# Separate gathers of expert rows u and v: u by pair, v by token with 32-column products, gelu once a tile

## The chip, the cores and the metric

The kernel runs on one core of a Trainium2 chip, as one program. The metric is device time in microseconds from the start to the end of an execution, as the median of several executions; lower is better. Engines are named as in the profile: PE (TensorE products; PEld its weight loads), DVE (VectorE), ACT (ScalarE), POOL (GpSimd, which issues the indirect gathers) and SP (SyncE, which issues the plain transfers). All data is float32.

## The reference

Two transformer blocks follow each other on 256 tokens of width 1024, beside 256 context tokens in the first one. Most of the work is projections, attention, pooling and convolution branches, none of which the change touches. What it touches is the expert layer (PEER), which runs three times: in layer 0 for the main tokens (`peer00`), in layer 0 for the context (`peer01`) and in layer 1 for the main tokens (`peer10`).

```python
def chunk(xc):                                   # 128 tokens
    q = (xc @ w_q).reshape(128, 8, 2, 128)       # 8 heads
    s = einsum('thid,hikd->thik', q, sub_keys)   # 128 keys in each half
    s1, i1 = top_k(s[:, :, 0], 16); s2, i2 = top_k(s[:, :, 1], 16)
    cand = s1[..., :, None] + s2[..., None, :]   # 256 candidates
    top_s, pos = top_k(cand, 16)
    eidx = take(i1 * 128 + i2, pos)              # one of 16384 experts
    gate = softmax(top_s)
    hid = gelu(einsum('td,thkd->thk', xc, u_emb[eidx]))
    return einsum('thk,thkd->td', gate * hid, v_emb[eidx])
```

So each token picks 8 x 16 = 128 experts, and for each of them one row of 1024 numbers of u and one of v is fetched. For 256 tokens that is 268 MB in each of the three layers.

## The kernel before

The 256 tokens of a PEER stage are two tiles of 128 tokens, a token on each partition. A stage first turns x (16 transposes), forms the queries from four weight chunks of 2 MB (`queries(c)`, L1168; chunk c waits for its load) and the scores of a head with its keys (`scores(step)`, L1180). There are 16 steps: step = 8 x tile + head. PE does `queries(0)`, `scores(0)` and `queries(1)` to `queries(3)` in this order, and only then goes on to the loop over the steps.

DVE turns scores into experts: `route_dve` (L1242 to L1277) finds the best 16 of 128 twice, the best 16 of their 256 sums, and from these the expert numbers ("experts") and the gates. It is a generator of ten pieces, and the routing of step + 1 is threaded between the dots of the running step, a piece after each.

A *pair* here is one (head, k): one expert for each of the tile's 128 tokens. For each of the 16 pairs of a step the engines do this:

- POOL issues one indirect gather (L1334): on each partition the token's expert row of `uv`, u and v side by side, 8 KB, so 1 MB a gather, into one of the eight slots of `ring`. It waits until PE has summed the pair that had the slot (`"sum", e - RING`), and behind the sixteenth gather of a step it waits until that gather has landed ("fetched"), because the index buffer of the step is used again.
- DVE forms the dot of the u half with x (L1300, the row called CUSTOM_DVE_ANT_0; x was copied into PSUM, L1289). The result is one number for each token.
- ACT forms gelu of these 128 numbers in four operations on one column (L1222 to L1225).
- DVE spreads gelu x gate on a diagonal 128 x 128 matrix (L1309).
- PE multiplies the diagonal by the v half, 2 x 512 columns, and sums over all 128 pairs of a tile in PSUM (L1200). The trace has two records for each such float32 product, so four for a pair.

After the last pair of a tile DVE scales the sum and adds it to h (L1319, L1324). Every order is written out by hand: each engine has a program of its own, in which an instruction waits for counts of other engines' finished operations, and everything behind a waiting instruction waits too. While `peer01` runs, `together` lays a part of layer 1's projections for the context beside it ("ahead": L1069, L1078 on PE and the operations near L1120 on DVE), in eight turns by slots; the loop's slots are counted by `yield`. The other two stages have nothing beside them.

## Time and profile before

| what | value |
|---|---|
| median of 3 executions | 4519.16 us (4517.67 to 4519.98) |
| the profiled execution, its own time | 4520.76 us |
| its span in the profile | 4519.5 us |
| busy: PE, DVE, ACT, POOL | 3599.4, 2209.3, 1248.7, 834.0 us |
| gather queue (q0) | 805.36 MB, 43.7% of 16 engines' span |
| chain that ended last, by engine | PE 52%, DMA 29%, DVE 11% |
| largest entry of that chain | transfers `big<-in_uv` 22% |

The profile is that of one execution. "Busy" is the time in which an engine had an instruction running, and PE's is not the same as PE at its peak, since products are pipelined. The chain is followed back from the last instruction, at each step to what released it; its shares tell which work set the end, averaged over stages that have different limits. That is why the windows of the PEER stages are read apart from the rest. A span is some 1.3 us shorter than the execution's own time.

### The profile page before, as it was taken

What the parts mean: (1) busy time and instruction counts of PE and PEld (TensorE: products, weight loads), DVE (VectorE), ACT (ScalarE), POOL (GpSimd) and SP (SyncE); (2) the same over time, 40 slices, a digit from 0 to 9 for tenths busy, and PEclk for the clock granted to TensorE, in tenths of its full rate; (3) what the DMA queues carried; (4) which work ended last, traced back from release to release, by engine and by line L of the source; (5) the groups of instructions that cost most, each with busy time, mean ns of one, the idle gap of its engine ahead of it and who ended that gap; (6) DMA issues with size and microseconds to landing.
All of it is one profiled execution on the core that took longest, in us unless ns stands there. A gap on an engine that the chain in (4) does not pass through costs nothing.

```text
span 4519.5 us, 30080 instructions
## 1 busy us (share of the span) xinstructions
PE 3599.4 (80%) x9346; PEld 1688.1 (37%) x9346; DVE 2209.3 (49%) x4937; ACT 1248.7 (28%) x3913; POOL 834.0 (18%) x872
## 2 busy tenths in 40 slices
PE   7799998878777777679898897777777777787786
PEld 1144444544422222254444443343522222234343
DVE  0101520462577777536777775333377777622132
ACT  0010000331244444324444442021244444411111
POOL 0000100000233333213233332000133333300000
PEclk9899999989999999889999998988899899998898
DMA  7712222022689898869999997212689898942322
GB/s 268 264 56 75 56 75 79 21 75 74 274 363 384 361 382 364 341 224 385 401 401 389 404 392 271 93 63 94 238 365 384 362 382 363 380 157 75 115 80 93
DMA packets 283753, 1087.17 MB, mean 241 GB/s; under 512 B 17180, under 2 KB 73500, under 8 KB 184256
## 3 DMA queue, kind: packets, MB, share of 16 engines
q0 software_dynamic: 110592, 805.36, 43.7%
q1 hardware_dynamic: 169672, 274.65, 17.6%
q10 hardware_dynamic: 3328, 5.24, 0.3%
q8 instruction: 73, 1.20, 0.1%
q14 instruction: 88, 0.72, 0.0%
HBM read 1078.79 MB, written 6.40 MB: 240 GB/s over the span
## 4 chain that ended last, share of the span: by engine, by line
PE 52%; DMA 29%; DVE 11%; issue 3%; POOL 2%; ACT 1%; SPq 1%; DVEq 0%; POOLq 0%; ACTq 0%
DMA big<-in_uv,smallu 22%; PE ps L221 18%; PE ps L1200 13%; PE ps L477 6%; PE ps L415 4%; PE ps L1168 3%; DVE tmp L1300 3%; DMA w<-in_w_in 2%; DMA w<-in_w_mod 2%; PE ps L1069 2%; PE ps L489 2%; DMA w<-in_peer_wq 2%; POOL big L1334 2%; DVE xT L1309 1%; PE ps L1078 1%
## 5 line engine op out<-in xcount | busy, mean ns | idle before, releaser
L1200 PE MATMUL ps<-big,xT 128*128 128x512 f32 x3072 | 1534.3, 637 | 441.0 <-DVE xT L1309 439.6
L1300 DVE CUSTOM_DVE_ANT_0 tmp<-big,ps 128x1024 f32<-128x1024 f32 x768 | 934.5, 1217 | 507.8 <-DMA big<-in_uv,smallu 504.9
L1200 PEld LDWEIGHTS ps<-big,xT 128*128 128x128 f32 x3072 | 582.1, 200 | 1302.9 <-DVE xT L1309 770.7
L1334 POOL DMA_INDIRECT big<-in_uv,smallu x768 | 727.7, 948 | 1646.0 <-PE ps L1200 1097.7
L221 PE MATMUL ps<-w,xT 128*128 128x512 f32 x1600 | 697.6, 598 | 31.7 <-DMA w<-in_w_in 26.4
L1222 ACT ACTIVATE xT<-xT 128x1 f32<-128x1 f32 x768 | 155.7, 203 | 1163.3 <-DVE xT L1300 1156.2
L221 PEld LDWEIGHTS ps<-w,xT 128*128 128x128 f32 x1600 | 306.2, 192 | 418.1 <-issue 410.7
L1309 DVE TENSOR_SCALAR xT<-ident,xT 128x128 f32<-128x128 f32 x768 | 274.6, 363 | 140.0 <-ACT xT L1225 140.0
L1225 ACT ACTIVATE xT<-xT 128x1 f32<-128x1 f32 x768 | 297.2, 387 | 25.7
L477 PE MATMUL ps<-w,xT 128*128 128x512 f32 x576 | 259.1, 612 | 54.4 <-DMA w<-in_w_in 53.2
L1224 ACT ACTIVATE xT<-xT 128x1 f32<-128x1 f32 x768 | 226.1, 294 | 25.1
L1223 ACT ACTIVATE xT<-xT,small 128x1 f32<-128x1 f32 x768 | 226.1, 294 | 24.9
L1168 PE MATMUL ps<-tmp,w 128*128 128x256 f32 x768 | 178.6, 396 | 39.8 <-DMA w<-in_peer_wq 37.7
L221 PE MATMUL ps<-w,small 128*2 128x512 f32 x384 | 169.1, 597 | 31.9 <-DMA w<-in_w_mod 31.0
L477 PEld LDWEIGHTS ps<-w,xT 128*128 128x128 f32 x576 | 112.5, 197 | 197.8 <-issue 189.3
L1168 PEld LDWEIGHTS ps<-tmp,w 128*128 128x128 f32 x768 | 152.8, 200 | 64.4 <-DMA w<-in_peer_wq 38.9
L415 PE MATMUL ps<-xT,w 128*128 128x512 f32 x384 | 165.1, 592 | 0.7 <-ACT big L393 0.7
L231 PE MATMUL ps<-ident,merged 128*128 128x128 f32 x208 | 43.0, 395 | 122.4 <-DVE merged L282 49.3
L1069 PE MATMUL ps<-w,merged 128*128 128x512 f32 x256 | 130.2, 617 | 5.4 <-DVE tmp L1121 4.9
L518 DVE TENSOR_SCALAR tmp<-tmp 128x512 f32<-128x512 f32 x36 | 15.4, 427 | 235.4 <-ACT tmp L508 233.6
L253 ACT ACTIVATE tmp<-h 128x1024 f32<-128x1024 f32 x22 | 23.2, 1056 | 383.6 <-DVE big L332 199.2
L366 POOL TENSOR_TENSOR small<-small 128x32 f32<-128x32 f32 x8 | 43.3, 5415 | 464.2 <-DVE small L356 464.2
(207 smaller groups left out, 2610.2 us busy)
## 6 DMA issues: line engine op xcount, KB each, us to landing
w<-in_w_in SPq DMA_DIRECT2D x48, 2048.0 KB
w<-in_w_mod SPq DMA_DIRECT2D x24, 2048.0 KB
w<-in_w_in SPq DMA_DIRECT2D x48, 512.0 KB
w<-in_peer_wq SPq DMA_DIRECT2D x12, 2048.0 KB
w<-in_w_out SPq DMA_DIRECT2D x8, 2048.0 KB
big<-in_uv,smallu POOLq DMA_INDIRECT x768
bc<-mods SPq DMA_DIRECT2D x20, 512.0 KB, 7.0
w<-in_conv_out_w SPq DMA_DIRECT2D x4, 2048.0 KB
```

Source lines behind the costliest of these rows:

```text
L221: ins = pe.e.matmul(self.ps[0:rows, b, :], lhs(k, tile), self.wk(s, kc)[:, k, :], start=k == 0, stop=k == kc - 1)
L415: ins = pe.e.matmul(self.ps[:, 3 * s + g, 0:n], view[:, k, g, :], self.xT[:, k, 0:n], start=k == 0, stop=k == KC - 1)
L477: ins = pe.e.matmul(self.ps[:, self.gate_bank(n, product, c, i), :], self.lhs(k, tile), self.wk(s)[:, k, :], start=k == 0, stop=k == KC - 1)
L1069: ins = pe.e.matmul(self.ps[:, 6 + i, :], xT[:, k, i * P:(i + 1) * P], proj_w[:, k, :], start=k == 0, stop=k == KC - 1)
L1168: ins = pe.e.matmul(self.ps[:, 5 + i % 3, 0:256], self.wk(c % 2)[:, k, g * P:(g + 1) * P], p["xT"][:, k, :], start=k == 0, stop=k == KC - 1)
L1200: ins = pe.e.matmul(self.ps[:, 2 + half, :], p["diag"][:, e % RING, :], p["ring"][:, e % RING, D + half * BANK:D + (half + 1) * BANK], sta ...
L1223: act.inc(act.x.activation(g1, g1, ACT.Identity, scale=0.044715 * ROOT, bias=self.root_2_pi))
L1224: act.inc(act.x.activation(g2, g1, ACT.Tanh, scale=x))
L1225: act.inc(act.x.activation(wt, g2, ACT.Identity, scale=x, bias=x), name, "gelu", e)
L1300: dve.inc(dve.e.tensor_tensor_reduce(out=p["junk"][k % 2], in0=p["ring"][:, e % RING, 0:D], in1=p["xc"], scale=1.0, scalar=0.0, op0=ALU.mu ...
L1309: dve.inc(dve.e.tensor_scalar(p["diag"][:, e % RING, :], self.ident[:, :], p["wt"][u][:, c:c + 1], p["gates"][u][:, c:c + 1], ALU.mult, AL ...
L1334: ins = pool.e.indirect_dma_start(p["ring"][:, e % RING, :], None, self.d["uv"], bass.IndirectOffsetOnAxis(p["eidx"][step % 2][:, k:k + 1] ...
```

## The change

The table `uv` becomes two tables, u and v, with rows of 4 KB. A gather now moves 128 such rows, 0.5 MB, and there are twice as many (512 in a stage instead of 256). The ring has 16 slots of 4 KB instead of 8 of 8 KB.

u is still gathered by pair. v is gathered by token: the 128 partitions then hold the 128 v rows of one token's experts, so that the sum over experts becomes a product that contracts over partitions. For that the expert numbers of a tile and its weights are turned by PE (`turn_experts`, `turn_weights`) so that a token is a column. `diag` now holds, for each token, a block of 32 columns with the token's weights in one of them and zeros in the others; four tokens that follow each other write to the four 32-partition pieces of the PSUM bank. Gelu is formed once a tile on 128 x 128 numbers instead of once a pair on one column, so the spread (L1309), the four ACT operations and their waits go.

The order of rows in the ring, and so of gathers, is fixed by `peer_order`: the 128 u rows of tile 0, the 128 v rows of tile 0, then the same for tile 1. "fetched" goes: the expert numbers of the two tiles have buffers of their own. The work ahead in `peer01` is laid over 512 slots instead of 256.

```diff
-RING, LAG = 8, 2
+RING, LAG = 16, 2
...
+                 diag=[self.tmp[:, :, :].rearrange("p a b -> p (a b)"), self.bc[:, 1:3, :].rearrange("p a b -> p (a b)")],
...
+    def peer_order(self):
+        return [(kind, P * tile + i) for tile in range(2) for kind in ("u", "v") for i in range(P)]
...
     def peer_pe(self, pe, l, stream):
...
+        def turn_experts(tile):
+            pe.wait_ge(self.dve, name, "experts", 8 * tile + 7)
+            pe.inc(pe.e.transpose(p["turnedE"], p["eidxf"][tile], self.ident[:, :]), name, "experts turned", tile)
+
+        def turn_weights(tile):
+            pe.wait_ge(self.dve, name, "weights", tile)
+            pe.inc(pe.e.transpose(p["turnedW"], p["g2"], self.ident[:, :]), name, "weights turned", tile)
...
-                pe.wait_ge(self.dve, name, "spread", e)
-                for half in range(2):
-                    ins = pe.e.matmul(self.ps[:, 2 + half, :], p["diag"][:, e % RING, :], p["ring"][:, e % RING, D + half * BANK:D + (half + 1) * BANK],
-                                      start=not head and k == LAG, stop=head == PEER_HEADS - 1 and k == TOPK + LAG - 1)
-                pe.inc(ins, name, "sum", e)
+        for at, (kind, e) in enumerate(self.peer_order()):
+            yield at
+            tile, n = e // P, e % P
+            if kind == "u":
+                step = e // TOPK
+                if e % TOPK == 0 and step % PEER_HEADS == 7:
+                    turn_experts(tile)
+                if e % TOPK == 2 and step + 1 < STEPS:
+                    scores(step + 1)
+                continue
+            if n == 0:
+                turn_weights(tile)
+                pe.wait_ge(self.dve, name, "diag", tile)
+                if tile:
+                    pe.wait_ge(self.dve, name, "summed", 0)
+            if n % 4 == 3:
+                m, slots = n // 4, [self.v_slot[e - 3 + j] for j in range(4)]
+                for half in range(2):
+                    for j in range(4):
+                        if not half:
+                            pe.wait_ge(self.gathered[slots[j]], name, "v", e - 3 + j)
+                        ins = pe.e.matmul(self.ps[32 * j:32 * j + 32, 2 + half, :], p["diag"][j // 2][:, (j % 2) * D + 32 * m:(j % 2) * D + 32 * m + 32],
+                                          p["ring"][:, slots[j], half * BANK:(half + 1) * BANK], start=m == 0, stop=m == 31)
+                pe.inc(ins, name, "sum", e // 4)
...
-        dve.inc(dve.x.tensor_tensor(p["eidx"][u], row[:, 0:16], row[:, 16:32], ALU.add), name, "experts", step)
+        dve.inc(dve.x.tensor_tensor(p["eidxf"][tile][:, cols], row[:, 0:16], row[:, 16:32], ALU.add))
+        dve.inc(dve.x.tensor_copy(p["eidx"][tile][:, cols], p["eidxf"][tile][:, cols]), name, "experts", step)
...
+    def gelu_dve(self, dve, name, p, tile):
+        x, g1, g2 = p["hid"][tile], p["g1"], p["g2"]
+        dve.inc(dve.x.tensor_tensor(g1, x, x, ALU.mult))
+        dve.inc(dve.x.tensor_scalar(g1, g1, 0.044715 * ROOT, ROOT, ALU.mult, ALU.add))
+        dve.inc(dve.x.tensor_tensor(g1, g1, x, ALU.mult), name, "inner", tile)
+        dve.inc(dve.x.tensor_tensor(x, x, p["gates"][tile], ALU.mult))
+        dve.wait_ge(self.act, name, "tanh", tile)
+        dve.inc(dve.x.scalar_tensor_tensor(out=g2, in0=g2, scalar=1.0, in1=x, op0=ALU.add, op1=ALU.mult), name, "weights", tile)
+
+    def diag_dve(self, dve, name, p, tile):
+        dve.wait_ge(self.pe, name, "weights turned", tile)
+        if tile:
+            dve.wait_ge(self.pe, name, "sum", 31)
+        for a in range(2):
+            out = p["diag"][a].rearrange("p (j r) -> p j r", j=2)[:, :, 0:D:33]
+            dve.inc(dve.x.tensor_copy(out, p["turnedW"][:, 64 * a:64 * a + 64].rearrange("p (j m) -> p j m", j=2)))
+        dve.mark(name, "diag", tile)
...
     def peer_dve(self, dve, l, stream, ahead=False):
...
+        for at, (kind, e) in enumerate(self.peer_order()):
+            yield at
+            if kind == "v":
+                continue
+            tile, step, k = e // P, e // TOPK, e % TOPK
...
+            if k == 0:
+                if step % PEER_HEADS == 7:
+                    dve.wait_ge(self.pe, name, "experts turned", tile)
+                    dve.inc(dve.x.tensor_copy(p["eidxT"][tile], p["turnedE"]), name, "eidxT", tile)
+                alone(routing)
+                routing = self.route_dve(dve, l, name, p, step + 1) if step + 1 < STEPS else iter(())
+            slot = self.u_slot[e]
+            dve.wait_ge(self.gathered[slot], name, "u", e)
...
+            row = p["ring"][:, slot, :]
+            dve.inc(dve.e.tensor_tensor_reduce(out=row, in0=row, in1=p["xc"], scale=1.0, scalar=0.0, op0=ALU.mult, op1=ALU.add,
+                                               accum_out=p["hid"][tile][:, e % P:e % P + 1]), name, "dot", e)
+            if k >= LAG:
+                next(routing, None)
+            if e % P == P - 1:
+                alone(routing)
+                self.gelu_dve(dve, name, p, tile)
+                self.diag_dve(dve, name, p, tile)
+                if tile:
+                    self.summed_dve(dve, name, p, 0, self.h[:, 2 * stream, :])
+        self.summed_dve(dve, name, p, 1, self.h[:, 2 * stream + 1, :])
...
     def peer_pool(self, pool, l, stream):
...
+        order = self.peer_order()
+        for at, (kind, e) in enumerate(order):
+            tile, n, slot = e // P, e % P, at % RING
+            if at >= RING:
+                before, b = order[at - RING]
+                if before == "u":
+                    pool.wait_ge(self.dve, name, "dot", b)
+                else:
+                    pool.wait_ge(self.pe, name, "sum", b // 4)
+            if kind == "u":
+                if e % TOPK == 0:
+                    pool.wait_ge(self.dve, name, "experts", e // TOPK)
+                table, index = self.d["u"], p["eidx"][tile][:, n:n + 1]
+            else:
+                if n == 0:
+                    pool.wait_ge(self.dve, name, "eidxT", tile)
+                token = 32 * (n % 4) + n // 4
+                table, index = self.d["v"], p["eidxT"][tile][:, token:token + 1]
+            ins = pool.e.indirect_dma_start(p["ring"][:, slot, :], None, table, bass.IndirectOffsetOnAxis(index, 0))
+            self.gathered[slot].inc(ins, name, kind, e)
```

What stands on the engines, at the three places that matter. First POOL in `peer00`, from its first gather on; the names after "waits" are the semaphores of the engines' finished operations (`dve_ops`, `pe_ops`) or of a ring slot (`gathered7`). Before:

```order
L1334 DMA big<-in_uv,smallu 128x2048 [waits dve_ops]
L1334 DMA big<-in_uv,smallu 128x2048 x7
L1334 DMA big<-in_uv,smallu 128x2048 [waits pe_ops] x8
L1334 DMA big<-in_uv,smallu 128x2048 [waits gathered7,pe_ops,dve_ops]
L1334 DMA big<-in_uv,smallu 128x2048 [waits pe_ops] x15
```

Now the same place, from the last two steps of tile 0's u rows to the first v rows:

```order
L1389 DMA big<-in_u,xT 128x1024 [waits dve_ops] x5
L1389 DMA big<-in_u,xT 128x1024 x11
L1389 DMA big<-in_u,xT 128x1024 [waits dve_ops] x4
L1389 DMA big<-in_v,xT 128x1024 [waits dve_ops] x16
L1389 DMA big<-in_v,xT 128x1024 [waits pe_ops]
L1389 DMA big<-in_v,xT 128x1024 x3
```

A u gather waits for DVE (the dot that frees its slot, and at a step's first gather the step's experts, after which eleven gathers find their slot free already); a v gather waits for DVE's dots while u rows hold the slots and then, in fours, for PE. The wait for a landed gather (`gathered7`) is gone.

Second DVE within a step of tile 0, with the last two pieces of routing (L1270 to L1277 before, L1289 to L1295 now) and the dots behind them (each dot is two rows, the second reads the accumulated column). Before:

```order
L1300 ISA tmp,xT<-big,ps 128x1024 [waits gathered3]
L1300 ISA xT 128x1
L1309 TENSOR_SCALAR xT<-ident,xT 128x128 [waits pe_ops,act_ops]
L1270 TENSOR_REDUCE xT<-xT 128x32 [waits dve_ops]
L1271 TENSOR_SCALAR xT<-xT 128x16 [waits dve_ops]
L1274 TENSOR_TENSOR smallu<-xT 128x16 [waits dve_ops]
L1276 RECIPROCAL xT<-xT 128x1 [waits dve_ops,act_ops]
L1277 TENSOR_SCALAR xT<-xT 128x16 [waits dve_ops]
L1300 ISA tmp,xT<-big,ps 128x1024 [waits gathered4]
L1300 ISA xT 128x1
L1309 TENSOR_SCALAR xT<-ident,xT 128x128 [waits pe_ops]
```

Now:

```order
L1357 ISA big,xT<-big,ps 128x1024 [waits gathered11]
L1357 ISA xT 128x1
L1289 TENSOR_REDUCE xT<-xT 128x32 [waits dve_ops]
L1290 TENSOR_SCALAR xT<-xT 128x16 [waits dve_ops]
L1291 TENSOR_TENSOR xT<-xT 128x16 [waits dve_ops]
L1292 CAST xT<-xT 128x16 [waits dve_ops]
L1294 RECIPROCAL xT<-xT 128x1 [waits dve_ops,act_ops]
L1295 TENSOR_SCALAR xT<-xT 128x16 [waits dve_ops]
L1357 ISA big,xT<-big,ps 128x1024 [waits gathered12]
L1357 ISA xT 128x1
L1357 ISA big,xT<-big,ps 128x1024 [waits gathered13]
```

The spread between a dot and a routing piece is gone, a cast has come in, and the dot writes its products over the row in the ring instead of into `tmp`. All routing still stands between u dots; none stands between v rows.

Third PE where tile 0's v sums begin. Before, a pair's two halves follow each other in every step of the stage (the rows behind `queries(3)`; the two rows of L1180 are the scores):

```order
L1168 MATMUL ps<-tmp,w 128x256 x7
L1180 MATMUL ps<-bc,bb 128x128 [waits dve_ops]
L1180 MATMUL ps<-bc,bb 128x128
L1200 MATMUL ps<-big,xT 128x512 [waits dve_ops]
L1200 MATMUL ps<-big,xT 128x512
```

Now the sums stand behind all eight heads' scores (L1191) and the turned weights (L1200 here):

```order
L1191 MATMUL ps<-bc,bb 128x128
L1200 MATMUL ps<-ident,xT 128x128 [waits dve_ops]
L1227 MATMUL ps<-big,tmp 32x512 [waits gathered0,dve_ops]
L1227 MATMUL ps<-big,tmp 32x512 [waits gathered1]
L1227 MATMUL ps<-big,bc 32x512 [waits gathered2]
L1227 MATMUL ps<-big,bc 32x512 [waits gathered3]
L1227 MATMUL ps<-big,tmp 32x512 x2
L1227 MATMUL ps<-big,bc 32x512 x2
L1227 MATMUL ps<-big,tmp 32x512 [waits gathered4]
```

The first products of a group of four tokens wait for one slot each; their second halves wait for nothing further. PE no longer sums while DVE forms dots: it does so after the last u dot of the tile.

## Rows read from the trace of the kernel before

**Rows 1.** Windows of three PEER stretches: engine busy (count), PEclk, DMA share, GB/s

```profile
1225.00:1533.00 308.00, 224.72 (x459) 86.86 (x460) 228.75 (x589) 131.67 (x454) 99.05 (x106) 0.91 0.92 374
2050.00:2770.00 720.00, 640.18 (x1627) 312.52 (x1625) 509.88 (x1288) 296.36 (x1011) 222.30 (x236) 0.95 0.98 390
```

**Rows 2.** Timeline of POOL at a step's end: start, length, operation [idle before <-releaser]

```profile
1441.64 0.94 POOL L1334 DMA_INDIRECT big<-in_uv,smallu  x1 [10.77 <-DMA big<-in_uv,smallu]
1442.88 0.94 POOL L1334 DMA_INDIRECT big<-in_uv,smallu  x1 [0.30 <-issue]
```

**Rows 3.** Timeline of DVE at the same step's end

```profile
1447.38 1.22 DVE L1300 CUSTOM_DVE_ANT_0 tmp<-big,ps 128x1024 f32<-128x1024 f32 x1 [3.51 <-DMA big<-in_uv,smallu]
1450.86 1.22 DVE L1300 CUSTOM_DVE_ANT_0 tmp<-big,ps 128x1024 f32<-128x1024 f32 x1 [2.25 <-DMA big<-in_uv,smallu]
```

**Rows 4.** Timeline of DVE at the start of a tile, eight gathers landed

```profile
1544.13 1.22 DVE L1300 CUSTOM_DVE_ANT_0 tmp<-big,ps 128x1024 f32<-128x1024 f32 x1
1545.50 1.22 DVE L1300 CUSTOM_DVE_ANT_0 tmp<-big,ps 128x1024 f32<-128x1024 f32 x1
1546.64 1.22 DVE L1300 CUSTOM_DVE_ANT_0 tmp<-big,ps 128x1024 f32<-128x1024 f32 x1
1547.79 0.34 DVE L1309 TENSOR_SCALAR xT<-ident,xT 128x128 f32<-128x128 f32 x1
1548.23 0.30 DVE L1235 MAX8 xT<-ps 128x8 f32<-128x128 f32 x1
1549.11 1.21 DVE L1300 CUSTOM_DVE_ANT_0 tmp<-big,ps 128x1024 f32<-128x1024 f32 x1
```

**Rows 5.** Timeline of DVE, nine dots with routing pieces between, none waiting for DMA

```profile
1190.14 1.21 DVE L1300 CUSTOM_DVE_ANT_0 tmp<-big,ps 128x1024 f32<-128x1024 f32 x1
1191.28 0.34 DVE L1309 TENSOR_SCALAR xT<-ident,xT 128x128 f32<-128x128 f32 x1
1191.65 0.29 DVE L1239 MAX8 xT<-xT 128x8 f32<-128x128 f32 x1
...
1212.25 1.21 DVE L1300 CUSTOM_DVE_ANT_0 tmp<-big,ps 128x1024 f32<-128x1024 f32 x1
```

**Rows 6.** Windows: gathers alone (8 KB rows), then weight loads alone (2 KB rows)

```profile
1413.00:1432.00 19.00, 16.58 (x34) 5.94 (x32) 17.63 (x47) 8.80 (x30) 7.54 (x8) 0.95 1.01 423
4.00:17.00 13.00, 0.00 (x0) 0.00 (x0) 0.00 (x0) 0.00 (x0) 0.00 (x0) 1.00 1.03 391
```

**Rows 7.** Timeline of weight loads: the pair products, then L638 with 64-row operands

```profile
1412.83 0.34 PEld L1200 LDWEIGHTS ps<-big,xT 128*128 128x128 f32 x1 [0.52 <-DVE xT L1309]
1416.07 0.19 PEld L1200 LDWEIGHTS ps<-big,xT 128*128 128x128 f32 x1 [0.24 <-issue]
...
855.61 0.19 PEld L638 LDWEIGHTS ps<-w 64*128 64x128 f32 x2 [0.24 <-issue]
```

**Rows 8.** Groups of PE by line: count, busy us, mean ns, idle before

```profile
L1069 PE MATMUL ps<-w,merged 128*128 128x512 f32 x256 | 130.2, 617 | 5.4 <-DVE tmp L1121 4.9 <-ACT xT L1222 0.6
L1078 PE MATMUL ps<-merged,w 128*128 128x256 f32 x384 | 98.1, 385 | 0.0
```

**Rows 9.** Timeline: start and end of each PEER stage's experts

```profile
1170.25 16.94 PE L1168 MATMUL ps<-tmp,w 128*128 128x256 f32 x64 [12.46 <-DMA w<-in_peer_wq]
1187.03 0.61 PE L1180 MATMUL ps<-bc,bb 128*128 128x128 f32 x4
...
1899.90 1.42 DVE L1319 TENSOR_TENSOR tmp<-ps,bc 128x512 f32<-128x512 f32 x2 [4.08 <-PE ps L1200]
...
1993.50 16.63 PE L1168 MATMUL ps<-tmp,w 128*128 128x256 f32 x64 [13.05 <-DMA w<-in_peer_wq]
...
2765.51 1.42 DVE L1319 TENSOR_TENSOR tmp<-ps,bc 128x512 f32<-128x512 f32 x2 [4.08 <-PE ps L1200]
...
3251.95 0.61 PE L1180 MATMUL ps<-bc,bb 128*128 128x128 f32 x4
...
3964.11 1.42 DVE L1319 TENSOR_TENSOR tmp<-ps,bc 128x512 f32<-128x512 f32 x2 [4.08 <-PE ps L1200]
```

More of the change, by code:

```diff
@@ L1177, in scores @@
                 pe.wait_ge(self.dve, name, "ranked", step - 1)
+            if step == PEER_HEADS:
+                pe.wait_ge(self.dve, name, "eidxT", 0)
+            if step == PEER_HEADS + 1:
+                pe.wait_ge(self.dve, name, "diag", 0)
             for i in range(2):
@@ L1242, in route_dve @@
     def route_dve(self, dve, l, name, p, step):
-        u = step % 2
+        tile, cols = step // PEER_HEADS, slice(step % PEER_HEADS * TOPK, step % PEER_HEADS * TOPK + TOPK)
         dve.wait_ge(self.pe, name, "scores", step)
@@ new lines, in diag_dve, with summed_dve @@
+    def diag_dve(self, dve, name, p, tile):
[6 more added lines that the diff above has]
+        dve.mark(name, "diag", tile)
+    def summed_dve(self, dve, name, p, tile, h):
+        t = self.merged[:, tile, :]
+        dve.wait_ge(self.row_in[0], "row", name, "gate")
+        dve.wait_ge(self.pe, name, "sum", 32 * tile + 31)
+        for half in range(2):
+            c = slice(half * BANK, (half + 1) * BANK)
+            dve.inc(dve.x.tensor_tensor(t[:, c], self.ps[:, 2 + half, :], self.bc[:, 0, c], ALU.mult))
+        dve.mark(name, "summed", tile)
+        for half in range(2):
+            c = slice(half * BANK, (half + 1) * BANK)
+            dve.inc(dve.x.tensor_tensor(h[:, c], h[:, c], t[:, c], ALU.add))
@@ L1283, in peer_dve @@
             dve.inc(dve.x.memset(self.bc[:, 5, BANK:BANK + SEQ + 2], 0.0))
+        for a in range(2):
+            dve.inc(dve.x.memset(p["diag"][a], 0.0))
         alone(self.route_dve(dve, l, name, p, 0))
-        for step in range(STEPS):
-            tile, head, u = step // PEER_HEADS, step % PEER_HEADS, step % 2
-            if not head:
+        routing = iter(())
+        for at, (kind, e) in enumerate(self.peer_order()):
+            yield at
+            if kind == "v":
+                continue
+            tile, step, k = e // P, e // TOPK, e % TOPK
+            if e % P == 0:
@@ L1312, in peer_dve @@
-            alone(routing)
-            if head == PEER_HEADS - 1:
-                dve.wait_ge(self.row_in[0], "row", name, "gate")
-                dve.wait_ge(self.pe, name, "sum", step * TOPK + TOPK - 1)
-                for half in range(2):
-                    c = slice(half * BANK, (half + 1) * BANK)
-                    t = p["junk"][1][:, c]
-                    dve.inc(dve.x.tensor_tensor(t, self.ps[:, 2 + half, :], self.bc[:, 0, c], ALU.mult))
-                dve.mark(name, "summed", tile)
-                for half in range(2):
-                    c = slice(half * BANK, (half + 1) * BANK)
-                    t, hh = p["junk"][1][:, c], self.h[:, tile + 2 * stream, c]
-                    dve.inc(dve.x.tensor_tensor(hh, hh, t, ALU.add))
+            if k == 0:
[4 more added lines that the diff above has]
+                routing = self.route_dve(dve, l, name, p, step + 1) if step + 1 < STEPS else iter(())
@@ new lines, in peer_dve @@
+            slot = self.u_slot[e]
+            dve.wait_ge(self.gathered[slot], name, "u", e)
+            if e % P == 0:
+                dve.until(dve.ops, dve.last)
+            row = p["ring"][:, slot, :]
[3 more added lines that the diff above has]
+                next(routing, None)
```

106 lines of the change are left out of this document (25 added, 81 removed).

## Prediction

> **What bounds the kernel now.** I read the page first: no engine is busy for the whole span, and the largest entry of the chain that ended last is the gathers. So I read windows over the PEER stages, where all the gathers are: the DMA engines are 92% busy there, and 98% while the work ahead runs beside `peer01` [rows 1]; PE and DVE are at 70 to 75% in the first window. The timeline of POOL shows where the missing 8% are: at a step's end POOL stands 10.77 us behind the landed sixteenth gather, then issues eight gathers 1.24 us apart [rows 2]. The first of these is used at 1447.38, 5.74 us after its issue, the second 3.48 us later [rows 3]. DVE waits for DMA on both sides of this gap, and it catches up when gathers lie ready [rows 4, 5]. So before, a stage runs at the pace of its transfers with a drained queue at each of 16 steps, and DVE's dots and routing, PE's sums and ACT's gelu all lie beside the transfers. A stage, from the end of `scores(1)` behind the queries to the first scaling of its last sum, takes 712.3 us in `peer00` (1187.64 to 1899.90), 755.4 in `peer01` (from 2010.13, the end of the queries) and 711.6 in `peer10` [rows 9].
>
> **The change part by part.** All rows of u of a tile now come before its v rows, and DVE has work only while u rows come. Two phases follow each other in a tile, and each has its own limit.
>
> *u phase, DVE.* Dots on landed rows start 1.14 us apart; a DVE operation that waits for the dot ahead of it starts 1.37 after the dot's start (1544.13 to 1545.50 is such a wait) [rows 4]. Nine dots with routing pieces 2 to 10 took 22.11 us with their spreads [rows 5]. There the piece starts 1.51 after its dot (1190.14 to 1191.65); without the spread it starts at 1.37, which saves 0.14 each, 1.26 in all. The added cast on 16 columns costs 0.2 (between nothing and the 0.34 of a 128-column operation). That gives 21.05. Piece 1 with its dot takes 2.47 and its piece starts at 1.59, so 2.25 now [rows 4]. Six dots have no piece, 6.84. A step of 16 u rows: 30.1 us. Its 16 gathers of 0.5 MB need 20.3 us (below), so DVE is the limit. The lag of 0.23 behind a dot could vanish (27.8 a step) or stay as long as before (31.5); I keep the measured 1.37.
>
> Tile 0 routes eight steps ahead (steps 1 to 8), tile 1 seven. Three dots of step 0 are done before `scores(1)` comes. So tile 0 takes 8 x 30.14 - 3.4 = 237.7, and tile 1 takes 7 x 30.14 + 18.2 = 229.2; each has 0.4 for the copy of the turned expert numbers. A step's first gather waits for "experts", which is ready only some 5 us (four bare dots and the gates) before DVE wants the row; a landing takes 4.5 (below) and the next ones come 1.27 apart. I put 0.5 us a step for this on 14 steps, 7 in a stage (between 0 and 2 a step, the second landing in rows 3 being 1 us late).
>
> *Turn to v.* Behind the last dot come gelu, the tanh, the turn on PE and two copies into `diag`, one after the other: nine operations of 128 columns or fewer at 0.34 and a wait of 0.1 [rows 4], 3.6 us (between 2.5 and 6). Tile 1 also scales tile 0's sum ahead of its own, 1.42 [rows 9], so 5.0.
>
> *v phase, DMA.* Sixteen v rows lie landed, since their slots are freed by the last sixteen dots; then the queue is empty until PE has summed four tokens. 112 gathers follow. Gathers alone move 8 KB rows at 423 GB/s, 19.4 ns of the stream a row, and weight loads move 2 KB rows at 391, 5.24 ns [rows 6]. Each further KB is then 2.36 ns, a 4 KB row 9.95, and the 128 rows of a gather 1.27 us. POOL's 1.24 [rows 2] is the lower end, 1.34 at the 2 KB rate the upper. The queue starts again 4.8 us after the first release: 0.3 to wake and 5.74 less half of the 2.48 us that 1 MB takes [rows 2, 3, 6].
>
> *v phase, PE.* A product of 512 columns is two records of 0.43 us at full clock (0.19 and 0.24), and of 0.86 at half clock, which PE had after idling [rows 7]. A token needs four records: 1.72 us if the four column pieces run one after the other, more than the 1.27 of its gather; 0.43 if they run side by side. The rows of before have no such pieces; the nearest are products whose operands lie on 64 of the 128 rows, and there two records start within one 0.43 [rows 7]. I take side by side. The Trainium skill (TensorE: Matmul & The Clock Gate, Part 3: Packing small matmuls — row/col tiling) says that weight loads overlap running products only if their row groups differ; the column pieces all use 128 rows, so by that rule they would run in turn, which is the first rival below. For whole products the trace does not bear the rule out: their weight loads, on the same 128 rows, fit into the 0.43. The first group runs at half clock: 2 halves x 2 x 0.86 + 0.3 = 3.7 us.
>
> A v phase: 3.7 + 4.8 + 111 x 1.27 = 149.5. Behind the last row: to the first dot of tile 1 1.3, and at the stage's end 2.2 for the last sum (0.86 for the row that lands last, some 0.9 for the four second halves, and waits).
>
> *What goes.* The four ACT operations and the spread cost nothing today beyond what DVE's terms have, since transfers hide them. The drained queue goes too, but its time is not won where DVE is the limit.
>
> *Weights beside gathers.* PE waits 12.46 us for the fourth query chunk [rows 9], which loads beside eight gathers issued at 1 MB per 1.24 us. Now the gathers ask for half as much, so the chunk should come earlier: 8 us, between 0 and 12.5.
>
> Sum for `peer00`: 238.1 + 3.5 + 3.6 + 149.5 + 1.3 + 229.6 + 3.5 + 5.0 + 149.5 + 2.2 - 8 = 777.8, against 712.3: +65.5. `peer10` the same, against 711.6: +66.2. In `peer01` the work ahead comes on top: its weights and stores, some 34 MB, lie half beside v rows (43 us at about 400 GB/s) and half beside u rows, where DMA has time to spare (10 us for late rows); its DVE operations beside u cost 10 and their end at a v phase 3. 843.8 against 755.4: +88.4. Between 20 and 100 for those 66. All three: +220.
>
> The sum is against the span of 4519.5, and 1.3 lie around it; the profiled execution (4520.76) is 1.6 above the median of the runs, so I add 220 to the median, 4519.2: **4739 us**.
>
> **The rivals.**
> 1. *Column pieces run in turn.* By the rule of the Trainium skill named above (TensorE: Matmul & The Clock Gate, Part 3) this is what happens. Then PE is the limit of the v phase: 128 x 1.72 = 220 and 4 more at half clock, against 151.7, +73 in each of four v phases. In `peer01` PE's work ahead (228.3 us in eight turns [rows 8]) adds 57 to each of two: 281 against 173, +108. Together +508: 5247. For it: no row shows column pieces side by side. Against it: the row pieces are.
> 2. *The queue stutters at each release of four slots*, by the 1 us that the second landing in rows 3 is late. 28 groups in six v phases: +168, 4907. Against it: twelve or more gathers stay in flight, while rows 3 show an empty queue.
> 3. *The u phase runs at the pace of its gathers* (ends faster). If DVE's routing slid under the dots instead of between them, a step would take 20.3 and not 30.6 us with its late rows: 10.3 x 45 steps = -464, 4275. The kernel is no slower from 25.7 us a step on. For it: operations overlap by some 0.08 us at their ends. Against it: rows 4 and 5 have DVE without a wait for DMA, and each operation still takes its length.
> 4. *The time stays*, by terms that cancel; there is no single mechanism for it.
>
> **How the numbers follow.** The forecast as summed has 0.74. Its bounds, not all at one end: the step's lag -104 or +61 over 45 steps, a gather -20 or +47 over 666, late rows -21 or +63, the chunk -13 or +24, the work ahead -46 or +34, the turn -7 or +14. Added in squares these are -118 and +109, so 4621 to 4848 holds nearly all of it. Rival 1 has 0.11, rival 2 0.08, rival 3 0.05, rival 4 0.02. The range runs from 4640 to 4880: it leaves out rivals 1, 3 and 4 whole, and rival 2 for the most part where the other terms come low. Faster by over 0.2% (9 us, about what a measurement of this kernel can tell) is rival 3: 0.05; within it 0.02; slower 0.93.
>
> **What would show it.** In the changed kernel's windows a tile should read as two halves: some 235 us with DVE at 90% or more and DMA near 65%, then some 150 with DVE idle and DMA near full. Dots in the u phase should start 1.14 apart where no piece stands between, and the chain should run through DVE in the u phases and through gathers of v in the others. In the v phase the four second halves of a group should start within some 0.1 us of each other; if they start 0.86 apart, rival 1 holds. The fourth query chunk should land some 8 us earlier. I am wrong if DVE waits for rows in most of a u phase, if PE is busy throughout the v phase, or if v rows land more than 1.4 us apart.

## The result, and the profile after

The changed kernel takes 4759.08 us, the median of 4 runs (4753.67 to 4763.0), against 4518.41 for the kernel before on the same chip: a ratio of 1.0534, with a 95% interval from 1.0516 to 1.0552. That is slower by 240.7 us, where 220 was forecast; 4759 lies in the range. The profiled execution has a span of 4761.7 us.

Four windows of `peer00` in the changed kernel answer to [rows 1]; the columns are the same. They are the u phase and the v phase of tile 0, then those of tile 1.

```profile
1184.00:1424.00 240.00, 8.97 (x29) 6.67 (x29) 220.55 (x554) 3.20 (x16) 116.14 (x123) 0.50 0.70 262
1428.00:1581.00 153.00, 132.20 (x511) 24.30 (x504) 0.69 (x1) 0.00 (x0) 114.79 (x123) 0.99 1.03 409
1582.00:1815.00 233.00, 8.46 (x30) 6.20 (x29) 216.43 (x524) 2.80 (x14) 116.75 (x125) 0.51 0.75 286
1819.00:1965.00 146.00, 125.88 (x466) 23.21 (x466) 1.45 (x3) 0.00 (x0) 110.30 (x118) 0.98 1.03 409
```

DVE is 92 to 93% busy while u comes, and the DMA engines are then busy for 0.70 and 0.75 of the time; they are full while v comes, and DVE does nothing there. Before, both ran beside each other in one stretch [rows 1]. The chain that ended last now reads PE 35%, DVE 26%, DMA 18%, POOL 13%.

Measured against the terms of the sum, all for `peer00`:

| stretch | forecast, us | measured, us | from |
|---|---|---|---|
| u phase, tile 0, with late rows | 241.6 | 240.4 | 1183.8 to 1424.24 |
| turn to v | 3.6 | 3.1 | to the first product, 1427.31 |
| v phase, to the first dot of tile 1 | 150.8 | 154.1 | to 1581.36 |
| u phase, tile 1 | 233.1 | 233.3 | to 1814.64 |
| turn and sum of tile 0 | 5.0 | 4.5 | to 1819.1 |
| v phase, to the first scaling | 151.7 | 161.1 | to 1980.21 |
| query chunk earlier | -8 | -6.8 | queries 72.0, now 65.2 |
| stage against before | +65.5 | +77.3 | 712.3 before [rows 9] |

`peer10` became 77.3 us longer too, `peer01` 82.2 (88.4 forecast): 236.8 together. The other 5.4 us of the two spans' difference lie in stages that the change does not touch.

The next rows are DVE's timeline in the changed kernel, from the end of the first step of `peer00` to the start of its second (L1357 is the dot, L1285 a piece of the routing; in square brackets the idle time before and what ended it):

```profile
1198.96 1.21 DVE L1357 CUSTOM_DVE_ANT_0 big<-big,ps 128x1024 f32<-128x1024 f32 x1
1200.10 0.08 DVE L1357 DVE_READ_ACCUMULATOR2_ANT xT<- 128x1 f32 x1
1200.22 0.69 DVE L1285 TENSOR_TENSOR xT<-xT,small 128x512 f32<-128x512 f32 x1
...
1211.29 1.22 DVE L1357 CUSTOM_DVE_ANT_0 big<-big,ps 128x1024 f32<-128x1024 f32 x1 [0.93 <-DMA big<-in_u,xT]
...
1213.34 1.22 DVE L1357 CUSTOM_DVE_ANT_0 big<-big,ps 128x1024 f32<-128x1024 f32 x1 [0.82 <-DMA big<-in_u,xT]
```

A piece starts 1.26 us after its dot (1198.96 to 1200.22), not 1.37, and late rows cost 1.75 us in the second step, not 0.5. In the twelve such waits of this u phase the idle time adds to 10.6 us, 1.5 a step over seven steps.

Two stretches of PE's timeline in the v phases show when the products run (L1227; `tmp` holds the diagonals of columns 0 and 1 of a group, `bc` those of columns 2 and 3; a row with x2 joins two records):

```profile
1427.31 1.07 PE L1227 MATMUL ps<-big,tmp 128*32 128x512 f32 x2 [0.67 <-DVE bc L1313]
1427.32 1.07 PE L1227 MATMUL ps<-big,bc 128*32 128x512 f32 x2
1428.16 1.07 PE L1227 MATMUL ps<-big,tmp 128*32 128x512 f32 x2
...
1432.04 0.59 PE L1227 MATMUL ps<-big,tmp 128*32 128x512 f32 x2
1432.05 0.60 PE L1227 MATMUL ps<-big,bc 128*32 128x512 f32 x2
1432.47 0.60 PE L1227 MATMUL ps<-big,tmp 128*32 128x512 f32 x2
1432.48 0.60 PE L1227 MATMUL ps<-big,bc 128*32 128x512 f32 x2
...
1965.55 1.05 PE L1227 MATMUL ps<-big,tmp 128*32 128x512 f32 x2 [0.23 <-DMA big<-in_v,xT]
1966.83 1.05 PE L1227 MATMUL ps<-big,bc 128*32 128x512 f32 x2 [0.23 <-DMA big<-in_v,xT]
1968.12 0.62 PE L1227 MATMUL ps<-big,bc 128*32 128x512 f32 x1 [0.24 <-DMA big<-in_v,xT]
```

The first group runs at half clock (0.85 apart), later groups at full clock. Four records start within 0.01 us, and the next four 0.43 later: the column pieces run side by side. At the end PE waits for each row, and rows come 1.28 us apart.

Last, POOL's timeline where it goes over to v (L1389 is the gather):

```profile
1408.68 0.94 POOL L1389 DMA_INDIRECT big<-in_u,xT  x1 [0.30 <-issue]
1409.92 0.94 POOL L1389 DMA_INDIRECT big<-in_v,xT  x1 [0.31 <-DVE smallu L1255]
...
1429.03 0.94 POOL L1389 DMA_INDIRECT big<-in_v,xT  x1 [0.30 <-DVE ps L1345]
1431.25 0.94 POOL L1389 DMA_INDIRECT big<-in_v,xT  x1 [1.28 <-PE ps L1227]
```

The last u row is issued at 1408.68, only 14 us before its dot, and v rows follow 1.24 apart behind it. A row lands some 6.5 to 6.7 us behind its issue here, so only nine of sixteen lie landed when the products begin at 1427.31; there is also no empty queue.

### The profile page after: what moved, and what is told of

Its sections match the earlier page's. It is cut to its first block, busy times and chain, and to the rows that moved or that the text cites. A ratio compares the mean times of both kernels' runs of the same rounds, so it can differ in the third digit from the quotient of the medians.

```text
span 4761.7 us, 26486 instructions
## 1 busy us (share of the span) xinstructions
PE 2902.6 (61%) x9358; PEld 1253.4 (26%) x9358; DVE 1996.0 (42%) x4271; ACT 353.5 (7%) x847; POOL 1549.5 (33%) x1640
## 3 DMA queue, kind: packets, MB, share of 16 engines
q0 software_dynamic: 221184, 805.40, 43.6%
q1 hardware_dynamic: 169672, 274.65, 16.7%
## 4 chain that ended last, share of the span: by engine, by line
PE 35%; DVE 26%; DMA 18%; POOL 13%; issue 6%; ACT 1%; SPq 1%; DVEq 0%; ACTq 0%; POOLq 0%
PE ps L224 17%; POOL big L1389 12%; DVE big L1357 11%; DMA big<-in_u,xT 6%; PE ps L480 5%; DMA big<-in_v,xT 5%; PE ps L418 3%; PE ps L1175 3%; DMA w<-in_w_in 2%; DMA w<-in_w_mod 2%; PE ps L492 2%; DMA w<-in_peer_wq 1%; DVE smallu L1259 1%; DVE smallu L1255 1%; PE ps L1227 1%
## 5 line engine op out<-in xcount | busy, mean ns | idle before, releaser
L1357 DVE CUSTOM_DVE_ANT_0 big<-big,ps 128x1024 f32<-128x1024 f32 x768 | 920.5, 1213 | 400.2 <-DMA big<-in_u,xT 398.0
L1389 POOL DMA_INDIRECT big<-in_u,xT x768 | 721.2, 939 | 901.7 <-DVE xT L1295 573.9
L1389 POOL DMA_INDIRECT big<-in_v,xT x768 | 721.9, 940 | 274.7 <-issue 207.3
L1227 PE MATMUL ps<-big,bc 128*32 128x512 f32 x1536 | 555.0, 618 | 87.3 <-DMA big<-in_v,xT 87.2
L1227 PE MATMUL ps<-big,tmp 128*32 128x512 f32 x1536 | 541.3, 620 | 37.3 <-DMA big<-in_v,xT 31.3
L1191 PE MATMUL ps<-bc,bb 128*128 128x128 f32 x192 | 50.5, 410 | 774.0 <-DVE smallu L1259 643.9
L1191 PEld LDWEIGHTS ps<-bc,bb 128*128 128x128 f32 x192 | 40.4, 287 | 791.4 <-DVE smallu L1259 532.7
L1227 PEld LDWEIGHTS ps<-big,bc 128*32 128x32 f32 x1536 | 98.7, 111 | 478.6 <-DMA big<-in_v,xT 372.5
L606 POOL COPY w<-big 128x512 f32<-128x512 f32 x32 | 18.5, 614 | 428.9 <-DVE merged L532 338.4
L1227 PEld LDWEIGHTS ps<-big,tmp 128*32 128x32 f32 x1536 | 76.7, 110 | 243.0 <-DMA big<-in_v,xT 181.8
```

The source lines that it names most:

```text
L1191: ins = pe.e.matmul(p["score"][:, i * P:(i + 1) * P], p["qT"][:, tile, g, :], p["keys"][:, g * P:(g + 1) * P], start=True, stop=True)
L1227: ins = pe.e.matmul(self.ps[32 * j:32 * j + 32, 2 + half, :], p["diag"][j // 2][:, (j % 2) * D + 32 * m:(j % 2) * D + 32 * m + 32], p["rin ...
L1357: dve.inc(dve.e.tensor_tensor_reduce(out=row, in0=row, in1=p["xc"], scale=1.0, scalar=0.0, op0=ALU.mult, op1=ALU.add, accum_out=p["hid"][t ...
L1389: ins = pool.e.indirect_dma_start(p["ring"][:, slot, :], None, table, bass.IndirectOffsetOnAxis(index, 0))
```

## The experiments

The theory: DVE's work, about 29 us for 16 rows with their routing where the gathers need 20.5, all stands in the u phases, and nothing of it lies beside v rows; the phases' lengths add. The rivals: the gathers of half the size and twice the number, or the 32-column products, cost the time. Ten kernels were run; ratios are to the kernel before, with 95% intervals.

**1. v of tile 0 and u of tile 1 by turns.**

```diff
-        return [(kind, P * tile + i) for tile in range(2) for kind in ("u", "v") for i in range(P)]
+        mixed = [row for i in range(P) for row in (("v", i), ("u", P + i))]
+        return [("u", i) for i in range(P)] + mixed + [("v", P + i) for i in range(P)]
```

> The changed kernel with one edit: the rows of the first tile's v and of the second tile's u are gathered by turns (v, u, v, u, ...) instead of one tile's 128 v rows and then 128 u rows. Theory 1, phases that add: a u phase is bound by VectorE (233 to 240 us for 128 rows) and a v phase by the gathers (128 rows x 1.28 us), so what was 154 + 233 us one after the other becomes 256 rows x 1.28 us = 328 us, with VectorE's 233 us hidden beside it. The three stages lose 59 to 75 us each: 4535 to 4585 us in all, likeliest 4560. Rival, the half-size gathers (twice the number of them, or 4 KB rows, or GpSimd's 512 issues) are what costs: their number and size are the same here, the time stays at 4759 us within 15 us.

4589.25 us, ratio 1.0162 (1.0142 to 1.0182): 170 us less than the changed kernel, 4 us above the expected range. The window of its mixed phase in `peer00`:

```profile
1428.00:1750.00 322.00, 203.25 (x522) 33.74 (x521) 220.40 (x517) 2.80 (x14) 235.77 (x252) 0.79 1.03 409
```

DVE's 220 us, which were a phase of their own, lie beside a full queue. From the first product (1424.59) to the end of the last dot (1752.59) it takes 328.0 us, where the changed kernel needs 154 + 233. Counted from the end of the queries, the first scaling of the last sum in `peer00` comes 57.5 us earlier (739.4 us against 796.9); in `peer10` it is 59.8, and in `peer01`, which carries the work ahead, only 46.1, which is where the expectation missed. Number and size of the gathers are unchanged, so they are not what costs these times.

**2. Dots over half a row.**

```diff
+            row = row[:, 0:BANK]
-            dve.inc(dve.e.tensor_tensor_reduce(out=row, in0=row, in1=p["xc"], ...
+            dve.inc(dve.e.tensor_tensor_reduce(out=row, in0=row, in1=p["xc"][:, 0:BANK], ...
```

> The changed kernel with one edit, which leaves out part of the computation: each dot product takes only the first 512 of a row's 1024 columns, the rows are gathered whole as before. Theory 1 (VectorE's dots and the routing set the u phases, nothing of it stands beside the v rows): a step's sixteen dots get shorter by about 16 x 0.53 = 8.5 us of 30.1, down to the 20.5 us that sixteen rows take to come in, or a little over: 5 to 8.5 us in each of 16 steps of three stages, 240 to 400 us less, 4360 to 4520 us in all, likeliest 4480 since the wait for the first rows of each step grows when the dots get shorter. Rival (gathers, their issue, or the products set the time): 4759 us within 20 us.

4549.36 us, ratio 1.0065 (1.0043 to 1.0087): 210 us less, 70 short of the likeliest value and outside the expected range. The u phases of `peer00` take 198.4 and 198.2 us, from the first dot behind `scores(1)`, or the first of tile 1, to the last one's end (239.6 and 233.4 with whole dots). DVE sets them, then, but not alone: in each step it now waits three or four times for late rows, some 5 us. The seventh run takes this up.

**3. The kernel before without its wait at a step's end.**

```diff
-        if step >= 2:
-            dve.wait_ge(self.pool, name, "fetched", step - 2)
...
-                if k == TOPK - 1:
-                    self.fetched_pool(pool, name, step)
```

> The kernel before with one edit: GpSimd no longer waits at a step's end for the sixteenth row to land, and VectorE no longer waits for that report two steps later (it has by then waited for each of those rows itself). The first theory on what the changed kernel gains on this side: the empty queue after each step (16 per stage, some 4.2 us each between the last landing and the first row of the next step) goes, and the gathers run through at 423 GB/s, 2.48 us a row: 256 x 2.48 = 635 us and a start of 10 where a stage took 712, so 64 us less in the first and the third stage, 15 to 60 less in the second, which carries other work: 4340 to 4400 us, likeliest 4375. Rival, the drain was covered by work of VectorE and TensorE that then becomes the bound (a step's VectorE work is some 40 us with the spreads): less than 10 us per stage, 4490 to 4519 us.

4389.75 us, ratio 0.9714 (0.9698 to 0.9731). It beats both kernels, with the old tables, order and products. Its window over `peer00`, and DVE's timeline in it (L1298 is the dot):

```profile
1190.00:1824.00 634.00, 494.34 (x1061) 184.69 (x1060) 510.70 (x1305) 299.63 (x1033) 235.32 (x247) 0.99 0.99 410
```

```profile
1460.18 1.22 DVE L1298 CUSTOM_DVE_ANT_0 tmp<-big,ps 128x1024 f32<-128x1024 f32 x1 [0.85 <-DMA big<-in_uv,smallu]
1462.67 1.22 DVE L1298 CUSTOM_DVE_ANT_0 tmp<-big,ps 128x1024 f32<-128x1024 f32 x1 [1.26 <-DMA big<-in_uv,smallu]
```

The queue is 99% busy where it was 92% [rows 1], rows come 2.49 us apart, and DVE waits for them. `peer00` and `peer10` take 646.1 us each from the end of `scores(1)`, 66 less than before. `peer01` takes 755.4 us, as before, where 15 to 60 less were expected: PE waits 66.6 us there for weights of the work ahead, which it did not do in the kernel before. So the drained queue, which the change also removes, was worth 128 us by itself, all in the two stages without work ahead.

**4. Two pieces of the routing behind each dot.**

```diff
             if k >= LAG:
                 next(routing, None)
+                next(routing, None)
```

> The changed kernel with one edit: two pieces of the next step's routing follow each dot instead of one, so a step's expert numbers are there some five dots earlier. Theory 1 adds here that the rows of a step come late because the expert numbers come late (GpSimd gets them at the eleventh dot of the step before), which costs 1.5 us in each u step and takes from the v phases the rows that could lie landed at their start: then the late rows go (10 to 12 us per tile) and the v phase begins with up to sixteen rows landed (10 to 13 us per tile). Per stage 40 to 48 us less, 4605 to 4640 us in all, likeliest 4620. Rival, the rows are late because the gathers cannot come faster: 4759 us within 15 us; or the routing's pieces in pairs wait for each other on VectorE and the gain is eaten: 4740 to 4780 us.

4681.49 us, ratio 1.0362 (1.0344 to 1.0379): 78 us less, little more than half of what was expected. In the u phases of `peer00` no dot waits for a row any more, and they take 227.9 and 222.3 us instead of 239.6 and 233.4. The v phases, from the end of the last dot, take 157.8 and 163.9 us, as in the changed kernel (157.0 and 165.5), although twelve rows instead of nine have landed when the products begin at 1413.28 (the twelfth was issued at 1406.32 and landed 6.9 us later). POOL's timeline in this kernel shows why:

```profile
1392.26 0.94 POOL L1390 DMA_INDIRECT big<-in_v,xT  x1 [0.30 <-DVE smallu L1255]
...
1411.29 0.93 POOL L1390 DMA_INDIRECT big<-in_v,xT  x1 [0.30 <-DVE xT L1301]
1417.22 0.94 POOL L1390 DMA_INDIRECT big<-in_v,xT  x1 [5.00 <-PE ps L1227]
```

It has issued sixteen v rows by 1411.29, finds no free slot, and stands for 5.00 us until PE has summed the first group. PE gets the seventeenth row at 1425.61, 8.4 us after its issue. The last two numbers of these windows are the DMA engines' busy share and GB/s:

```profile
1417.00:1420.00 3.00, 3.00 (x24) 0.74 (x20) 0.00 (x0) 0.00 (x0) 2.17 (x3) 0.75 0.33 87
1420.00:1425.00 5.00, 4.65 (x32) 0.96 (x24) 0.00 (x0) 0.00 (x0) 3.78 (x5) 1.00 0.95 309
```

A full ring at the turn means an empty queue a moment later, and the two cancel.

**5. The edits of 1 and 4 together.**

> The changed kernel with the edits of the first and of the fourth run together: v rows of the first tile and u rows of the second by turns, and two pieces of the routing behind each dot. If the phases add, the first u phase gets 226 us as in the fourth run (235 in the first), the mixed phase stays at the gathers' 256 x 1.28 = 328 us and the last v phase at 163: 9 us less per stage than the first run, 4550 to 4570 us. Rival, VectorE's chain of dots and routing still sets the mixed phase's length: more than 15 us less per stage, below 4545 us.

4543.17 us, ratio 1.0056 (1.0039 to 1.0072): 46 us less than the first run, just past both the expected range and the rival's bound. From the end of the queries to the first scaling of the last sum, `peer00` takes 18.5 us less than in the first run, `peer10` 19.3 and `peer01` 13.0. In `peer00` 13.1 of them are there at the first product, where 9 were expected, and 5.4 come in the mixed phase, which begins with rows landed and takes 322.6 us. Its later dots still wait for rows:

```profile
1703.39 1.22 DVE L1358 CUSTOM_DVE_ANT_0 big<-big,ps 128x1024 f32<-128x1024 f32 x1 [1.33 <-DMA big<-in_u,xT]
1705.95 1.22 DVE L1358 CUSTOM_DVE_ANT_0 big<-big,ps 128x1024 f32<-128x1024 f32 x1 [1.33 <-DMA big<-in_u,xT]
```

So the time meets the rival's bound, but its mechanism does not show: the gathers set that phase and DVE does not.

**6. Column after column.**

```diff
-                for half in range(2):
-                    for j in range(4):
+                for j in range(4):
+                    for half in range(2):
```

> The changed kernel with one edit: of each group of eight products, both halves of the row go through one set of 32 columns before the next set begins, instead of the four sets in turn for one half and then for the other. If the products owe their speed to neighbours in the queue that write different columns (four records begin within 0.43 us), then only one pair in four still overlaps: 13 x 0.43 = 5.6 us for four rows that come in 5.12 us, up to 16 x 0.43 = 6.9 us if none does, and the v phases become TensorE's: 25 to 66 us more in each of six, 4880 to 5160 us. Rival, the order in the queue plays no part, each product is short by itself: 4759 us within 15 us.

4753.8 us, ratio 1.0528 (1.0512 to 1.0545): no change. PE's timeline in the middle of a v phase of this kernel:

```profile
1440.56 0.62 PE L1227 MATMUL ps<-big,bc 128*32 128x512 f32 x1
1440.58 0.59 PE L1227 MATMUL ps<-big,tmp 128*32 128x512 f32 x1
1441.01 2.30 PE L1227 MATMUL ps<-big,bc 128*32 128x512 f32 x6
1443.12 0.62 PE L1227 MATMUL ps<-big,tmp 128*32 128x512 f32 x1
```

Only the last record of one column set and the first of the next start together (1440.56 and 1440.58). Eight records take 2.56 us, which is six starts of 0.43. The expectation had counted thirteen starts for four rows; there are twelve, as the groups overlap too: 5.12 us, exactly what four rows take to come in. The time told nothing about the rival, and the ninth run replaced this one.

**7. Half dots and two pieces behind each.**

> The second run's kernel (dot products over 512 of 1024 columns only, which leaves out half of each) with two pieces of the routing behind each dot. The second run's steps took 24 to 25 us where sixteen rows take 20.5. If what held them is the loop from the expert numbers over the gather and the dots to the next expert numbers, a step now falls to 20.5 to 22 us, 60 us less per stage than in the second run: 4350 to 4420 us. Rival, the gathers cannot run faster beside the dots: 4549 us within 20 us.

4434.24 us, ratio 0.9819 (0.9803 to 0.9834): 115 us less than the second run, 14 us above the expected range. The u phases fall to 176.2 and 178.0 us, about 22 a step. So it was in the main the loop from expert numbers over gather and dots to the next expert numbers that held the second run. This kernel, which leaves out half of each dot, is 82 us faster than the kernel before and still 44 slower than the third run's with its whole dots: DVE's time for a u row, with the late expert numbers, is most of what the new order costs, not all of it.

**8. The work ahead beside u rows alone.**

```diff
-                yield first + (last - first) * share
+                at = first + (last - first) * share
+                yield at / 2 + (128 if at >= 256 else 0) if last == 512 else at
```

> The changed kernel with one edit: the work ahead that the second stage carries is placed beside the rows of u alone (positions 0 to 128 and 256 to 384 of 512) instead of beside all rows. In the changed kernel it lengthens the v phases of that stage by 24 and 13 us (the queue is full there, 405 GB/s with the weights' share in it) and the u phases by 1 and 10. If it is the weights' bytes on the full queue that cost, the v phases lose these 37 us and the u phases (queue busy to 0.8) gain 5 to 20: 4725 to 4745 us. Rival, the work ahead costs its own time wherever it stands: 4759 us within 6 us, or more if VectorE's part of it now all lies where VectorE is the bound.

4737.8 us, ratio 1.0489 (1.0474 to 1.0504): 21 us less. The v phases of `peer01` get shorter by 21 and 14 us, the u phases longer by 9 and 4. So most of what the weights cost, they cost where the queue is full.

**9. All pieces in one set of columns.**

```diff
-  ins = pe.e.matmul(self.ps[32 * j:32 * j + 32, 2 + half, :], ..., start=m == 0, stop=m == 31)
+  ins = pe.e.matmul(self.ps[0:32, 2 + half, :], ..., start=m == 0 and j == 0, stop=m == 31 and j == 3)
```

> The changed kernel with one edit, by which the sums of three of the four sets of rows go to the wrong place: all four pieces of a group write the first set of 32 columns, so no two neighbours in the queue write different columns. In the sixth run the pieces stood column after column and twelve starts of 0.43 us for four rows made 5.12 us, just the time in which four rows come in, so its time told nothing. If pieces overlap only where they write different columns, sixteen starts of 0.43 us now make 6.9 us for four rows: 220 us for a v phase instead of 154 to 165, somewhat less added in the second stage, whose v phases are longer already: 5060 to 5160 us. Rival, a piece takes 0.43 us for two records whatever its columns: 4759 us within 15 us.

5209.58 us, ratio 1.152 (1.1503 to 1.1538). PE's timeline in a v phase:

```profile
1440.54 1.88 PE L1227 MATMUL ps<-big,tmp 128*32 128x512 f32 x4
1442.26 1.88 PE L1227 MATMUL ps<-big,bc 128*32 128x512 f32 x4
```

Four records take 1.72 us: 0.43 each, one after the other, 6.9 for four rows. `peer00` and `peer10` get 129 and 124 us longer, `peer01` 201: PE has its work ahead beside the products there and is busy throughout the v phases. The expectation had put less on that stage than on the others, which is why the time lies above its range. The first rival of the forecast put this case at 5247.

**10. The third run's kernel with u and v gathered apart.**

```diff
+                ins = pool.e.indirect_dma_start(p["ring"][:, e % RING, 0:D], None, self.d["u"], bass.IndirectOffsetOnAxis(index, 0))
...
+                ins = pool.e.indirect_dma_start(p["ring"][:, e % RING, D:2 * D], None, self.d["v"], bass.IndirectOffsetOnAxis(index, 0))
+                self.gathered_v[e % RING].inc(ins, name, "v", e)
```

> The third run's kernel (the kernel before without its wait at each step's end) with one edit: each pair's row is fetched as two gathers, u and then v, of 128 x 4 KB each, instead of one of 128 x 8 KB; 512 gathers per stage instead of 256, in the old order, with the old products. By the mixed phase of the first run two halves take 2.56 us, where the third run's whole rows come 2.49 us apart: 256 x 0.07 = 18 us per stage, 4430 to 4460 us, likeliest 4445. Rival 1, the size costs nothing: 4390 us within 8 us. Rival 2, GpSimd's 512 issues of 1.24 us (636 us per stage) fall behind when it also waits for slots: over 4480 us.

4383.59 us, ratio 0.9699 (0.9686 to 0.9712): the same as the third run, which by the time alone is the first rival. By the profile both things are true. `peer00` and `peer10` each take 659.2 us from the first dot behind `scores(1)` to the first scaling of the last sum, where the third run takes 643.6: the 15.6 us that smaller gathers cost, near the 18 expected. They come back elsewhere. The waits of PE for weights, over the whole kernel, in the third run (us in total, times, longest):

```profile
PE ps L1200 <- DMA w<-in_w_in: 66.6, 6, 11.5
...
PE ps L1168 <- DMA w<-in_peer_wq: 37.6, 3, 12.6
```

and in the tenth, where the first of these is gone:

```profile
PE ps L1169 <- DMA w<-in_peer_wq: 12.4, 3, 4.7
```

The queries save 25 us, and `peer01` takes 744.4 instead of 750.7. Little of the 66.6 us is won there: PE's sums now wait 69.2 us for the spread, where they waited 16.7 in the third run. POOL's 512 issues did not fall behind.

## Why the prediction was right or wrong

**The bound of the two phases** held. Windows of the changed kernel, the second run (less DVE work per row, 210 us less) and the first (DVE's work put beside gathers, 170 us less) show that DVE sets the u phases and the gathers the v phases, and that the loss is their addition. The third run shows the other side: with the drain gone and the old order kept, `peer00` takes 646 us, where the changed kernel takes 796. In the old order smaller gathers cost 15.6 of these 150 us (tenth run). The other 135 or so are put down to separating the two; mixing half of the rows gave back 57.5 of them (first run).

**"A step of 16 u rows: 30.1 us"** failed in its inner terms. The step was read as no wait and a lag of 1.37 us behind a dot. The lag is 1.26, which makes a step of about 29.1 (30.83 from 1204.57 to 1235.40, less 1.75 of waiting), and the late rows take the rest, 1.5 us a step where 0.5 was put. Both ends were in the bounds and their errors opposite; that the u phases came out within 1.2 us was luck. The fourth run shows the late rows to be real: 11.7 and 11.0 us a phase go when expert numbers come earlier.

**"Sixteen v rows lie landed"** failed. The late expert numbers put the last u rows close before their dots, and the v rows queue up behind them in one stream. The phase is then 128 rows of 1.28 us behind the last u row, partly hidden under the last dots and the turn in tile 0, hardly in tile 1, where step 15 has no routing and its dots follow the gathers' pace. That is 3.3 us more than forecast in the first v phase and 9.4 in the second, which makes up the 11.8 that the forecast of a stage lacks. The fourth run came nearer to the assumption, with twelve rows landed, and the phase was no shorter: the restart of the empty queue, put at 3.7 + 4.8 = 8.5 us from the first product to the seventeenth row, measured 12.3 (1413.28 to 1425.61). Why a gather into the empty queue took 8.4 us from issue to use there, where rows 3 had 5.7, stays open; the queue moved 309 GB/s between 1420 and 1425, where it moves 409 in a v phase.

**A gather of 128 rows of 4 KB in 1.27 us** held: 1.28 at 409 GB/s. **The column pieces side by side** held, and the first rival fell: four records start within 0.01 us in the changed kernel, and one after the other when all write one set of columns (run 9). The statement of the Trainium skill (TensorE: Matmul & The Clock Gate, Part 3: Packing small matmuls — row/col tiling) that weight loads overlap running products only where the row groups differ is not borne out by these rows: all pieces use the same 128 rows. The same page, in "Why this matters for your kernels", tells to put small outputs on different sets of 32 partitions of PSUM to get them to run concurrently; with that the trace agrees, 0.43 us for four records against 1.72.

**The stutter** (rival 2) did not appear: 409 GB/s in the v windows, and one wait of POOL of 1.28 us at the turn. **The u phase at the gathers' pace** (rival 3) fell: DVE is 92 to 93% busy.

**The work ahead** was put at 66 us on top of the stage and cost about 53 (849.0 against 796.4). Its place was right in the main: 24 and 13 us more in the v phases, 1 and 11 in the u phases of `peer01`, and the eighth run moves the cost as the bytes would. The u side was priced too high. **The query chunk** gained 6.8, 11.4 and 9.0 us where 8 were put.

## What to carry to other kernels

Where two resources are each busy for most of a stretch beside each other, an order that sorts the work by resource can turn the longer of the two into their sum, and what it saves in each must then outweigh that. Before rebuilding an order to get rid of a stall, remove the stall alone: here two waits less in the old order gave 128 us, the new order cost 241. For a ring that one engine fills and another empties, ask at each turn whether it is full (then the queue runs dry behind it) or late (then the rows do), since either takes the head start away.

## What the runs showed of the hardware

In the third and the tenth run, how long another transfer took on the full queue went with the size of the gathers' rows. Beside 8 KB rows a 512 KB weight load of the work ahead took 43.1 us from issue to landing, beside 4 KB rows 26.7. The rows of the transfers' view, first of the third run and then of the tenth, over 2050 to 2600 us (count, size, median us to landing):

```profile
w<-in_w_in SPq DMA_DIRECT2D x18, 512.0 KB, 43.1
```

```profile
w<-in_w_in SPq DMA_DIRECT2D x18, 512.0 KB, 26.7
```

The Trainium skill (DMA: Bandwidth & Descriptors, Queues, rings and completion order) says that a DMA engine goes round the queues that have work, a packet from each in turn. The trace agrees with that in direction: with rows half as long, in twice as many packets (221184 against 110592 in the gathers' queue), the weights came sooner. In the u phases PE had a granted clock of 0.50, the lower of its two levels, with 9 us of work in 240, and the first group of a v phase began at that level; its cost lay under the stream of gathers.
